# One kernel, one core: attention scores from split fp32r operands, with the low parts of two heads on different halves of the rows

### What is the reference?

```python
def mixer_fox_nsa(h, w_in, ...):
    proj = h @ w_in             # fq fk fv ff | nq kc vc ks vs kw vw ng
    log_f = log_sigmoid(ff + b_f)
    # fox, 8 heads of 64: causal softmax of q.k/8 + c_t - c_s, c = cumsum(log_f)
    # NSA, 8 heads of 64 in 2 key groups, each with ALiBi and a sigmoid gate:
    #   compressed keys (31 blocks through an MLP), selected blocks, window of 512
    # (for 512 tokens the selection and the window hold all causal keys)
    return concatenate([o_fox, o_nsa], axis=-1) @ w_out
```

### What does the change do?

Queries and keys of the attention become fp32r tiles. A scaled block is written to a raw tile by VectorE; ScalarE copies its high part by halves of 64 rows, VectorE subtracts for the low part. A query tile holds a head's high part in that head's 64 rows and its low part in the other 64; the keys' high part stands in both halves. One pass over 128 rows thus gives high and low query times high key, and a 64-row pass adds high query times low key. The 64-row passes of two heads come one behind the other, on different row halves and banks. The fox decay, also split, enters the scores by an fp32r pass with a selecting column (`pick`) instead of a spread table, and the causal hiding moves into the bias that VectorE adds (`past`). GpSimd builds `dist` and `past` at the head of `attention`. The DMAs that doubled the keys' rows are gone, score buffers go from 6 to 4, and other tiles are placed in freed room. In the first block one gain vector is loaded and turned ahead of the other small rows, steps of the scan's preparation stand one block earlier, and the load and split of the last panel ahead of `w_out` move past the projection.

```diff
-        self.fq, self.fk = f.sb("fq", [P, FOX_H, T]), f.sb("fk", [P, FOX_H // 2, T])
+        self.fq = f.sb("fq", [P, FOX_H, T], F32R)
+        self.nq_at = -(-f.k.nc.sbuf_base // 32) * 32
+        self.nq = f.sb("nq", [P, FOX_H, T], F32R)
+        self.fk_hi = f.sb("fk_high", [P, FOX_H, T], F32R)
+        self.ks_hi, self.kw_hi, self.ks_lo, self.kw_lo = (f.sb(n, [P, GROUPS, T], F32R) for n in ("ks_high", "kw_high", "ks_low", "kw_low"))
...
+        self.fk_lo = f.sb("fk_low", [P, FOX_H // 2, T], F32R)
+        self.steep = f.sb("steep", [P, T], F32R)
+        self.kc_hi, self.kc_lo = (f.sb(n, [P, GROUPS, 32], F32R) for n in ("kc_high", "kc_low"))
...
+    def raw_of(s):
+
+        n, m = groups[s]
+        return heads[:, 6 + m, :] if ATTN_IN[n] == "doubles" else heads[:, 4 + s % 2, :]
+
+    def parts_of(s):
+
+        n, m = groups[s]
+        name = ATTN_IN[n]
+        if name == "doubles":
+            hi, lo = ((a.ks_hi, a.ks_lo), (a.kw_hi, a.kw_lo))[m]
+            both = [(g, half) for g in range(GROUPS) for half in range(2)]
+            return [(halves[g], hi[halves[half], g, :]) for g, half in both], \
+                [(halves[g], hi[halves[g], g, :], lo[halves[half], g, :]) for g, half in both]
+        i = 2 * int(name[2]) + m
+        if name[0:2] == "fk":
+            return [(halves[e], a.fk_hi[halves[half], 2 * i + e, :]) for e in range(2) for half in range(2)], \
+                [(halves[e], a.fk_hi[halves[e], 2 * i + e, :], a.fk_lo[halves[e], i, :]) for e in range(2)]
+        q = a.fq if name[0:2] == "fq" else a.nq
+        return [(halves[e], q[halves[e], 2 * i + e, :]) for e in range(2)], \
+            [(halves[e], q[halves[e], 2 * i + e, :], q[halves[1 - e], 2 * i + e, :]) for e in range(2)]
+
+    def highs_before(s):
+        return sum(len(parts_of(x)[0]) for x in parted if x < s)
...
-        k.load_panels(sp, g0 + 6)
-        sp.wait_ge(*freed(2))
-        for g in range(GROUPS):
-            for half in range(2):
-                for src, dst in ((ks_raw, a.ks), (kw_raw, a.kw)):
-                    sp.dma_start(dst[half * HD:(half + 1) * HD, g, :], src[g * HD:(g + 1) * HD, :]).then_inc(doubled, 16)
         k.load_panels(sp, k.lookahead("attn_in"))
-        sp.wait_ge(doubled, 16 * 4 * GROUPS)
...
-            if s in spread_at:
-                h = s - spread_at[0]
-                if h == 0:
-                    pe.wait_ge(summed, 1)
-                    pe.wait_ge(cut, 1)
-                    pe.wait_ge(kept_gates, 3)
-                elif h >= 2:
-                    pe.wait_ge(kept, h - 1)
-                pe.matmul(ps[:, 6 + h % 2, :], pick[:, h, :], soft, start=True, stop=True).then_inc(spread, 1)
...
+            if s in parted:
+                act.wait_ge(by_dve, done_by_dve)
+                for rows, to in parts_of(s)[0]:
+                    act.copy(to, raw_of(s)[rows]).then_inc(high, 1)
...
+            if s in parted:
+                dve.wait_ge(high, highs_before(s + 1))
+                for rows, hi, to in parts_of(s)[1]:
+                    dve.tensor_tensor(to, raw_of(s)[rows], hi, ALU.subtract).then_inc(low, 1)
...
+                dve.tensor_copy(a.steep[0:FOX_H], soft).then_inc(steep_high, 1)
+                dve.wait_ge(steep_high, 1)
+                dve.tensor_tensor(a.steep[32:32 + FOX_H], soft, a.steep[0:FOX_H], ALU.subtract).then_inc(steep_low, 1)
...
-    n_steps, slots = len(steps), 6
+    n_steps, slots = len(steps), 4
...
-                    q, keys = {"fox": (a.fq, a.fk[:, i, :]), "slc": (a.nq, a.ks[:, i // 2, :]),
-                               "win": (a.nq, a.kw[:, i // 2, :]), "cmp": (a.nq, a.kc[:, i // 2, :])}[kind]
-
-                    def tile(e, t):
-                        q_t, keys_e = q[:, 2 * i + e, t * P:(t + 1) * P], keys
+                    g = i // 2
+
+                    def parts(e, t):
+
+                        q = (a.fq if kind == "fox" else a.nq)[:, 2 * i + e, t * P:(t + 1) * P]
                         if kind == "cmp":
-                            return pe.matmul(ps[:, 3 * e, t * 32:(t + 1) * 32], q_t, keys_e, start=True, stop=True)
+                            return ps[:, 3 * e, t * 32:(t + 1) * 32], q, a.kc_hi[:, g, :], a.kc_lo[rows_of(e), g, :]
                         bank, c = s_at[e][t]
                         n = (t + 1) * P
-                        return pe.matmul(ps[:, bank, c:c + n], q_t, keys_e[:, 0:n], start=True, stop=kind != "fox")
-
-                    def hide(e, t):
-
-                        bank, c = s_at[e][t]
-                        return pe.matmul(ps[:, bank, c + t * P:c + (t + 1) * P], k.ident[:], a.future[:], start=False, stop=True)
-
+                        hi, lo = {"fox": (a.fk_hi[:, 2 * i + e, 0:n], a.fk_lo[rows_of(e), i, 0:n]), "slc": (a.ks_hi[:, g, 0:n], a.ks_lo[rows_of(e), g, 0:n]),
+                                  "win": (a.kw_hi[:, g, 0:n], a.kw_lo[rows_of(e), g, 0:n])}[kind]
+                        return ps[:, bank, c:c + n], q, hi, lo
 
                     for group in ([(0, 1)], [(1, 3), (0, 3)], [(1, 2), (0, 2)], [(1, 0), (0, 0)], [(1, 1)]):
                         if group == [(1, 1)]:
                             pe.wait_ge(crossed, s + 1)
-                        for e, t in group:
-                            last = tile(e, t)
-                        if kind == "fox":
-                            for e, t in group:
-                                last = hide(e, t)
+                        made = [(e, t, *parts(e, t)) for e, t in group]
+                        for e, t, out, q, hi, lo in made:
+                            if kind == "fox":
+                                h = 2 * i + e
+                                pe.matmul(out, a.pick[:, h:h + 1].broadcast_to([P, P]), a.steep[:, 0:(t + 1) * P], start=True, stop=False)
+                            pe.matmul(out, q, hi, start=kind != "fox", stop=False)
+                        for e, t, out, q, hi, lo in made:
+                            last = pe.matmul(out, q[rows_of(e)], lo, start=False, stop=True)
...
-                        bias, by = (a.forget[:, h, 0:n], 1.0) if kind == "fox" else (a.dist[:, T - n:T], slope(h))
+                        bias, by = (a.past[:, T - n:T], 1.0) if kind == "fox" else (a.dist[:, T - n:T], slope(h))
...
+                pool.iota(a.dist[:], [[-1, T]], base=T - P, channel_multiplier=1, allow_small_or_imprecise_dtypes=True).then_inc(masked, 1)
+                pool.wait_ge(masked, 1)
+                pool.memset(a.past[:], 0.0).then_inc(masked, 1)
+                pool.wait_ge(masked, 2)
+                for n, mask in enumerate((a.dist, a.past)):
+                    if n:
+                        pool.wait_ge(masked, 3)
+                    pool.affine_select(out=mask[:], in_=mask[:], pattern=[[-1, T]], compare_op=ALU.is_ge, fill=BIG, base=T - P,
+                                       channel_multiplier=1).then_inc(masked, 1)
...
+        pe.wait_ge(gain_landed, 16)
+        pe.transpose(ps[:, 7, 0:KT], t.vec_a[0:KT], k.ident[0:KT, 0:KT]).then_inc(gain_turned, 1)
```

More of the change, by code:

```diff
@@ L488, in _ @@
         k.load_panels(sp, 2)
-        for dst, src in rows_rest:
+        for dst, src in rows_a[8:] + rows_rest:
             sp.dma_start(dst, src).then_inc(rest_landed, 16)
@@ L551, in _ @@
         load_log_exp(act)
-        for dst, src in rows_a[:8]:
-            act.dma_start(dst, src).then_inc(rows_landed, 16)
+        for n, (dst, src) in enumerate(rows_a[:8]):
+            act.dma_start(dst, src).then_inc(rest_landed if n else gain_landed, 16)
         def token_root(i, tile, junk, landed, col, squared, logged, rooted):
@@ L605, in _ @@
                 act.copy(t.z[:, c % 2, 1:T + 1], bank).then_inc(evicted, 1)
-            if s % 2:
+            if s % 2 and s + 1 < len(groups):
                 k.split_high(act, 0, 0, s // 2 + 2)
@@ L671, in _ @@
         dve.memset(t.z[:, :, 0:1], 0.0).then_inc(zeroed, 1)
+        dve.wait_ge(gain_turned, 1)
+        dve.tensor_copy(x_gain, ps[:, 7, 0:KT]).then_inc(gain_copied, 1)
         for i in range(TT):
@@ L688, in _ @@
         dve.wait_ge(rest_turned, 1)
-        dve.tensor_copy(k.col_b[:], ps[:, 3, 0:N_B])
-        dve.tensor_copy(k.pe_T[:], ps[:, 3, P:P + 64].rearrange("p (v i) -> p v i", v=2)).then_inc(rest_copied, 1)
+        dve.tensor_copy(k.col_a[:, KT:N_A], ps[:, 3, KT:N_A]).then_inc(rest_copied, 1)
+        dve.tensor_copy(k.col_b[:], ps[:, 3, P:P + N_B]).then_inc(rest_copied, 1)
+        dve.tensor_copy(k.pe_T[:], ps[:, 3, 2 * P:2 * P + 64].rearrange("p (v i) -> p v i", v=2)).then_inc(rest_copied, 1)
+        dve.wait_ge(rest_copied, 3)
         for s, (kind, b) in enumerate(groups):
-            if s % 2:
+            if s % 2 and s + 1 < len(groups):
                 k.split_low(dve, 0, 0, s // 2 + 2)
@@ L816, in _ @@
             if s == 0:
-                pe.wait_ge(rest_landed, 16 * len(rows_rest))
-                pe.transpose(ps[:, 3, 0:N_B], t.vec_b, k.ident[0:N_B, 0:N_B])
```

(78 more changed lines are left out.)

116 lines of the change are left out of this document (50 added, 66 removed).

### What does the profiler show before the change?

How to read it: one execution, slowest core, us unless ns; L and a number is a source line. 1 busy time by engine, 2 the same in 40 slices (tenths; PEclk the granted TensorE clock), 3 DMA queues, 4 the chain that set the end, 5 groups by cost and what they waited for, 6 DMA issues and landing times. The chain is left out here.

```text
span 2031.4 us, 32856 instructions
## 1 busy us (share of the span) xinstructions
PE 1925.9 (95%) x13808; PEld 1553.7 (76%) x13808; DVE 890.8 (44%) x1314; ACT 727.1 (36%) x1227; POOL 231.5 (11%) x308
## 2 busy tenths in 40 slices
PE   7998889779999999999899899999999999999998
PEld 5776777747888888787765588888888988888887
DVE  4344667454433343443256645333322444333223
ACT  6532444243421332232356544222222453222222
POOL 3011656200000000200133200000140000000000
PEclk9998999989999999999799999999999899999999
DMA  5311000003232322552100022232232112322221
GB/s 176 104 63 63 24 3 4 4 9 104 87 100 90 97 95 92 102 133 83 63 1 1 1 68 98 83 104 83 78 122 91 63 42 83 103 84 94 83 88 68
DMA packets 152708, 149.02 MB, mean 73 GB/s; under 512 B 13660, under 2 KB 150010, under 8 KB 152570
## 3 DMA queue, kind: packets, MB, share of 16 engines
q1 hardware_dynamic: 152444, 146.96, 23.0%
q10 hardware_dynamic: 126, 0.04, 0.0%
HBM read 143.84 MB, written 2.10 MB: 72 GB/s over the span
## 5 line engine op out<-in xcount | busy, mean ns | idle before, releaser
L243 DVE TENSOR_TENSOR weight_low<-weight_ring,weight_high 128x2048 fp32r<-128x2048 f32 (+2 forms) x141 | 300.4, 2131 | 509.0 <-ACT weight_high L234 508.9
L234 ACT CAST weight_high<-weight_ring 128x2048 fp32r<-128x2048 f32 (+2 forms) x141 | 249.8, 1772 | 356.2 <-PE psum L263 355.6
L261 PE MATMUL psum<-tail_operand_high,weight_high 128*128 128x512 f32 (+1 forms) x768 | 292.9, 381 | 6.3 <-DVE tail_operand_low L2688 5.5
L263 PE MATMUL psum<-tail_operand_high,weight_low 128*128 128x512 f32 (+1 forms) x768 | 290.7, 379 | 0.0
L262 PE MATMUL psum<-tail_operand_low,weight_high 128*128 128x512 f32 (+1 forms) x768 | 290.6, 378 | 0.0
L261 PE MATMUL psum<-tail_hidden_high,weight_high 128*128 128x512 f32 (+1 forms) x520 | 182.7, 351 | 2.5 <-DVE tail_hidden_low L3134 2.5
L263 PE MATMUL psum<-tail_hidden_high,weight_low 128*128 128x512 f32 (+1 forms) x520 | 182.1, 350 | 0.0
L262 PE MATMUL psum<-tail_hidden_low,weight_high 128*128 128x512 f32 (+1 forms) x520 | 182.1, 350 | 0.0
L261 PEld LDWEIGHTS psum<-tail_operand_high,weight_high 128*128 128x128 f32 x768 | 145.6, 190 | 37.8 <-DVE tail_operand_low L2688 5.0
L262 PEld LDWEIGHTS psum<-tail_operand_low,weight_high 128*128 128x128 f32 x768 | 145.6, 190 | 29.6 <-issue 0.5
L263 PEld LDWEIGHTS psum<-tail_operand_high,weight_low 128*128 128x128 f32 x768 | 145.7, 190 | 29.3
(11 more groups left out here) (401 smaller groups left out, 3085.5 us busy)
## 6 DMA issues: line engine op xcount, KB each, us to landing
weight_ring<-in_w_ff SPq DMA_DIRECT2D x32, 1024.0 KB, 5.2
weight_ring<-in_ffn_w_gate SPq DMA_DIRECT2D x22, 1024.0 KB, 5.1
weight_ring<-in_ffn_w_up SPq DMA_DIRECT2D x22, 1024.0 KB, 5.1
weight_ring<-in_ffn_w_down SPq DMA_DIRECT2D x16, 768.0 KB, 4.6
weight_ring<-in_rw_in SPq DMA_DIRECT2D x11, 1024.0 KB, 5.2
weight_ring<-in_ffn_w_down SPq DMA_DIRECT2D x16, 640.0 KB, 4.2
weight_ring<-in_attn_w_in SPq DMA_DIRECT2D x9, 1024.0 KB, 5.5
weight_ring<-in_w_out SPq DMA_DIRECT2D x4, 1024.0 KB, 5.2
```

Source lines behind the costliest of these rows:

```text
L234: act.copy(self.w_hi[:, slot, 0:n], self.ring[:, slot, 0:n]).then_inc(self.panel_high, 1)
L243: dve.tensor_tensor(self.w_lo[:, slot, 0:n], self.ring[:, slot, 0:n], self.w_hi[:, slot, 0:n], ALU.subtract).then_inc(self.panel_low, 1)
L261: pe.matmul(out, w_hi, x_hi, start=start, stop=False)
L263: return pe.matmul(out, w_lo, x_hi, start=False, stop=stop)
```

### What were the times without the change?

| | |
|---|---|
| time, median of 3 runs | 2035.69 us (2034.49 to 2036.05) |
| the profiled execution | 2033.07 us, span 2031.4 us, mean granted clock 0.978 |
| TensorE busy | 1925.9 us (95%) |
| VectorE busy | 890.8 us (44%) |
| ScalarE busy | 727.1 us (36%) |
| GpSimd busy | 231.5 us (11%) |

### Did it help?

New time over old: 0.9896, so faster.

The changed kernel takes 2014.58 us (median of 4 runs, 2013.10 to 2018.16) against 2035.87 us before (median of 4 runs too): 21.3 us less, a ratio of 0.9896 with a 95% interval of 0.9881 to 0.9912. The profiled execution took 2013.93 us with a span of 2012.2 us, 19.2 us less than the span before, at a mean granted clock of 0.978 as before.

What follows compares the result with a forecast made beforehand. TensorE was taken to bound the kernel where the change acts, with the VectorE and ScalarE chain then beginning to end last. 13 + 10 + 9 + 2 + 1 - 3 = 32 us, so 2004 us, 8 times in 10 between 1993 and 2017.

Steps and rivals of the forecast that it cites:

- the start: Start of the kernel: the change gives about 1 us there.
- Score passes: Attention scores of one step: first pass about 1.3 us, second about 0.9 us if halves overlap; 2.3 us less of TensorE.
- What ends last: Selected and window steps: the chain through VectorE and ScalarE begins to end last; 8.4 us a step, 13 us in eight.
- Fox steps: Four fox steps of the attention: each falls from 11.3 to about 8.8 us, 10 us in all.
- hiding products: Fox steps: each loses eight products that do the causal hiding, 2.6 us.
- decay pass: Fox steps: each takes one more fp32r pass for the decay, 1.3 us.
- strongest way to a slower kernel: Copies delay projection panel splits and less TensorE work brings a low clock through the attention: 2045 us; slower 0.05.
- the eight products that spread the decay: They go from a stretch that TensorE fills: 9.0 us gained.
- 3 us of other work: GpSimd's masks at the head of attention and more ScalarE and VectorE work per projected block cost 3 us.
- these copies delay the panels: Projection: many copies and subtractions by halves delay the splitting of weight panels; part of the way to 2045 us.
- compressed steps: Compressed steps of the attention, at 0.60 of the clock: 2 us gained.
- four buffers instead of six: Attention score buffers: fewer cost nothing, as a buffer is asked for after it is turned anyway.

### Why was the prediction right, and where not?

The time, 2014.58 us, lies inside the forecast range of 1993 to 2017 us, and "faster" was right. The sum behind it was 32 us and the measured gain is 21.3 us, and its parts were off in both directions. That the time lies in the range is in part luck: the first block gave some 10 us where 1 us was forecast. Without these 9 us more the time would have been about 2024 us, outside the range.

- **The main cause of the gain.** Half of it lies in the first block, which the prediction gave about 1 us. With the first block's edits alone in the kernel before (one gain vector loaded and turned ahead of the other small rows, the scan's preparation one block earlier, a panel's load and split moved), the time fell from 2034.51 to 2024.03 us, 10.5 us. Three waits of TensorE shrank or went: at the start for all small rows (first product with a low operand 3.2 us earlier), ahead of the head sums (6.9 to 2.9 us), and one of 4.6 us at the start of the scan. The step that failed was taking the start as a side matter without reading what TensorE waits for there; the waits were in the trace of before. The rest of the gain is 4.2 us in the attention's projection, 4.4 us in the attention and 1.1 us behind it, read from the two profiles.
- **Score passes.** The prediction priced the fp32r passes by the spacing of the long products, 0.232 us for 512 columns, and took 1.3 + 0.9 = 2.2 us for a step (2,560 columns at that spacing are 1.2 us). They take 3.86 us, against 4.41 us in fp32. High passes alone do take 1.45 us, so the spacing was nearly right. What was left out is the price of going from 128-row to 64-row passes and back, ten times a step. With the same passes in two groups instead of five (four changes) the scores take 2.79 us, and the kernel took 2000.64 us against 2034.51 us before. With the low passes over all 128 rows, so with no change, they take 2.74 us, though the kernel then took 2017.20 us, at a lower clock. A price of at most 0.18 us a change follows from the two groups, and a weight load takes 0.18 to 0.19 us. In the traces the load behind a change starts only with its own pass; between passes of one row count it starts 0.12 to 0.18 us ahead. The overlap of two heads' halves is real (0.50 us for two passes of 0.49 us), but here it saves less than the changes cost. The Trainium skill, "TensorEngine Tiling (Array Packing)", section "Key Properties", says that changing the tiling mode, not just the tile, drains TensorE, and that different tiles can load weights and multiply in parallel. The traces agree with both, by the late loads behind a change and the 0.50 us for two passes.
- **What ends last.** The prediction let the chain through VectorE and ScalarE end last at 8.4 us a step. TensorE still did, at 9.5 us, with 0.8 us of waits. With the low passes of these steps left out, that chain ended last at 8.0 us. Selected and window steps gave 4.5 us in eight, not 13.
- **Fox steps.** The prediction had 11.3 to 8.8 us. Its own terms do not add up to that: 11.3 - 2.3 (scores) - 2.6 (hiding products) + 1.3 (decay pass) is 7.7 us, and no reason is given for the 1.1 us between. At full clock the step went from 11.86 to 10.71 us, 4.6 us in four steps instead of 10. The decay pass came as forecast: 5.12 us with it against 3.86 without, 1.26 us. The score passes gave 0.55 us instead of 2.3, and the hiding products had taken 6.19 - 4.41 = 1.8 us, not 2.6, since the records whose busy time the prediction used overlap those of other products.
- **The clock in the fox steps.** Even the 4.6 us did not show. The stretch took 43.6 us before and 43.7 us after, as the granted clock fell to 0.50 for some 14 us in it; that took nearly 5 us. The prediction named such a low clock, with less work on TensorE, as its strongest way to a slower kernel, and this part of it came true. Whether it is the lighter work that lowers the clock is not settled. The profiles of the six kernels with the new score passes show such a fall in the fox steps. The two with the old ones, before and with the first block's edits alone, do not, though TensorE waits as long there. Filling with products the wait of 1.5 us at whose end it fell moved the fall some 7 us, to a place with 13 us of unbroken work ahead of it, and did not make the kernel faster (2015.52 us). So the waits alone do not explain the fall.
- **Projection.** Taking away the eight products that spread the decay (9.0 us) and adding 3 us of other work was to give 6 us; it gave 4.2. TensorE waits 4.2 us for weight panels whose split stands behind four copies of 0.64 us on ScalarE. With the split put first that wait is gone and the projection ends 5.1 us earlier in the profile, some 9 us in all, about the whole of the spreading products. The timed runs of that kernel, 2011.81 us, spread too far to show it. The forecast that these copies delay the panels was right in kind.
- **Small terms.** The compressed steps gave 0.3 us instead of 2 (their first lowering to that of the fox steps took 28.8 and then 28.5 us, at a clock near 0.5 both times). No engine waited for the masks that GpSimd builds at the head of the attention. Having four buffers instead of six added no wait of VectorE: its idle time ahead of the lowering is released by TensorE's scores alone.

### What carries over to other kernels?

Price a pass by its neighbours. Here each change between 128-row and 64-row passes cost up to 0.18 us, so passes of one row count belong together: two groups instead of five took 33.9 us off the kernel before, where the change as made took 21.3; some 3 us of the difference are the clock's. A low-order term can be cheaper over all 128 rows than packed on halves; here that held for the step (8.35 against 9.5 us) and not for the kernel, whose clock was lower.

After a change that is thought of as one thing, lay the starts of the same instructions of both traces side by side; here half of the gain was in edits that look like a side matter. And where an engine's queue holds both the next weight panel and new small work, try the panel first; here it took away a wait of 4.2 us in the profile.

### What did the runs show of the hardware that was not expected?

- 128-row and 64-row fp32r passes in turn: two 512-column high passes take 0.67 us from their start to the start of the low passes, where two products in a row take 0.46 us. The weight load behind a change of the row count starts only with its own pass. Two low passes of 128 columns take 0.26 us (1105.38 to 1105.64 us), nearly as long as one of 256 (0.31 us): there the streaming hardly counts.
- A small fp32r form can cost more than fp32: the lone 256-column tile takes 0.29 + 0.31 = 0.60 us in two passes (1102.40 to 1103.00 us), where the fp32 one took 0.43 us (1044.47 to 1044.90 us in the fox step of before).
- The granted clock fell again, to 0.50, within five microseconds in which TensorE was busy 70%, and stayed there for some 14 us of nearly full work. The same share of idle time did not lower it before the change. With that wait filled, it fell behind 13 us in which TensorE was busy without a break.
